# Projections of the first block as 2x2 block products with seven products, in a two-block f32 kernel on Trainium2

## What was changed

The pair of weight blocks of one projection slot (q with k, v0 with v1, z0 with z1), taken with the two halves of the 1024 features and the two halves of the tokens, becomes a 2x2 block product, computed with seven products of four matmuls each where eight halves-of-halves stood (two rows, two token halves, two feature halves). The sums of token blocks are made once (`tok_1`, `tok_2` on DVE, `tok_3`, `tok_4` on POOL); half of the blocks of hn are stored negated. The sums of weight blocks are made for each slot and head by six DMAs that POOL issues (two copies, three accumulating ones, and a later accumulating one). Products 6, 7, 3, 4 are added to a bank that still holds an earlier product. ACT takes out products 1, 6, 5, 4 and DVE adds or subtracts products 2, 7, 3 to what ACT wrote. The scaled copy for the convolution and the silu of z are then separate ACT instructions on whole rows. Two memsets move from DVE to POOL, and the scaling of hn is done in 16 halves instead of 8 rows. The rest of the diff renumbers semaphores and buffers.

```diff
-        SCAN_SIDE = ("v1a", "v1b", "z0a", "z0b", "z1a", "z1b")
-        LAST_SIDE = ("z1a", "z1b", "w1a", "w1b")
+        ORDER7 = "1265734"
+        BY_ACT, BY_DVE = "1654", "273"
+        KHB = KD // 2
+        GAPS = tuple("Q" + y for y in ORDER7) + tuple("V" + y for y in ORDER7[0:5])
+        LAST_GAPS = tuple("Z" + y for y in ORDER7[0:4])
+        SCAN_SIDE = tuple("V" + y for y in ORDER7[5:]) + tuple("Z" + y for y in ORDER7)
+        LAST_SIDE = tuple("Z" + y for y in ORDER7[4:]) + ("w1a", "w1b")
...
+            if nxt:
+                big_ = [(GAPS[g], i + 1, 0, KHB)]       # one product, four matmuls, in each of 12 places
...
+        tok_b12, tok_nb11, tok_b21, tok_nb22 = hn[:, 0:KHB, HALF:L], hn[:, 0:KHB, 0:HALF], hn[:, KHB:KD, 0:HALF], hn[:, KHB:KD, HALF:L]
...
-            def dense(name, n, ks=range(KD)):
+            def product(name, n, ks=range(KHB)):
+                x, y = name
+                a11, a12, a21, a22 = quarters(x)
+                w, tok, sum_ = {"1": (a11, tok_nb11, None), "2": (a12, tok_b21, None), "6": (sum_2, tok_2, "ws2"), "5": (sum_1, tok_1, "ws1"),
+                                "7": (a21, tok_3, "ws3"), "3": (a12, tok_nb22, "ws4"), "4": (a22, tok_4, None)}[y]
...
+                    if sum_:
+                        pe.wait_ge(*up(sum_, 16 * (TRIO_NO[x, n] + 1)))
...
+                    ins = mm(o, w[:, k * P:(k + 1) * P], tok[:, k, :], start=(k == 0 and y in "125"), stop=(k == KHB - 1), skip_group_check=y in "6734")
...
-                todo = [(x, k) for x in scan_side(i) for k in range(EARLY if x[0] in EARLY_ROWS else KD)]
+                todo = [(x, k) for x in scan_side(i) for k in range(EARLY if x[0] in EARLY_ROWS else KHB)]
                 def fill(j):
                     for (name, of), k in todo[len(todo) * j // 24:len(todo) * (j + 1) // 24]:
...
+        @block.gpsimd
+            def sums(x, n):
+                g = TRIO_NO[x, n]
+                a11, a12, a21, a22 = quarters(x)
+                last = TRIOS[g - 1] if g > 0 else None
+                pool.wait_ge(*up(SLOT_SEM[x], 32 * (n + 1)))
+                if last:
+                    pool.wait_ge(*up("side_mm", side_no(last[0] + "5", last[1])))
+                G.dma_start(sum_1, a22).then_inc(s["wc1"], 16)
+                G.dma_start(sum_2, a11).then_inc(s["wc2"], 16)
+                pool.wait_ge(*up("wc1", 16 * (g + 1)))
+                G.dma_start(sum_1, a21, accum_op=ALU.add).then_inc(s["ws1"], 16)
+                pool.wait_ge(*up("ws1", 16 * (g + 1)))
+                pool.wait_ge(*up("wc2", 16 * (g + 1)))
+                G.dma_start(sum_2, sum_1, accum_op=ALU.add).then_inc(s["ws2"], 16)
+                G.dma_start(a21, a11, accum_op=ALU.add).then_inc(s["ws3"], 16)
+            def late_sum(x, n):
+                g = TRIO_NO[x, n]
+                a12 = quarters(x)[1]
+                pool.wait_ge(*up("ws2", 16 * (g + 1)))
+                pool.wait_ge(*up("side_mm", side_no(x + "2", n)))
+                G.dma_start(a12, sum_2, accum_op=ALU.add).then_inc(s["ws4"], 16)
...
+            G.tensor_tensor(tok_3, tok_b12, tok_nb22, ALU.add).then_inc(s["tpl"], 1)
+            G.tensor_tensor(tok_4, tok_b21, tok_2, ALU.subtract).then_inc(s["tpl"], 1)
+            G.memset(T64, 0.0).then_inc(s["tpl"], 1)
+            G.memset(Ub[1], 0.0).then_inc(s["tpl"], 1)
...
+            def evict(name, n):                          # ACT: products 1, 6, 5, 4
+                row, b = {"1": (0, 0), "6": (0, 1), "5": (1, 1), "4": (1, 0)}[y]
+                A(whole(x, row)[:, b * HALF:(b + 1) * HALF], src, ACT.Silu if name == "Z4" else ACT.Copy,
+                  scale=-1.0 if y in "16" else 1.0).then_inc(s["ap"], 1)
...
+            def combine(name, n):                        # DVE: products 2, 7, 3
+                dve.wait_ge(*up("side_mm", side_no(name, n)))
+                dve.wait_ge(*up("ap", AP_NO[x + {"2": "1", "7": "5", "3": "6"}[y], n]))
+                row, b = {"2": (0, 0), "7": (1, 1), "3": (0, 1)}[y]
+                o = whole(x, row)[:, b * HALF:(b + 1) * HALF]
+                V.tensor_tensor(o, o, PS[:, side_bank(name, n), 0:HALF], ALU.subtract if y == "3" else ALU.add)\
+                    .then_inc(s["dp"], 1)
...
+                    if l > 1 and nxt:                    # invert, DVE
+                        combine("Q" + "_273"[l - 1], n)
                     pairs(i, l)
...
+                    if c == 2:                           # scan, DVE
+                        normalise(n)
+                        combine("Z2", i)
+                    if c == 4:
+                        pair_mask(0, n)
+                        pair_matrix(n)
+                        combine("Z7", i)
+                    if c == 5:
+                        combine("Z3", i)
                 if nxt:
                     start_inverse(n)
...
-    nc = _bacc.Bacc("TRN2", target_bir_lowering=False, num_devices=1)
+    nc = _bacc.Bacc("TRN2", target_bir_lowering=False, num_devices=1, dynamic_dma_scratch_size=1024)
```

More of the change, by code:

```diff
@@ L154 @@
 assert _at == P
-GDN_SIDES = 189
+GDN_EVS = 93
 REUSED = {
@@ L347, in two_blocks @@
         EARLY_ROWS = ("w0a", "w0b", "w1a", "w1b")
-        LAST_SIDE = ("z1a", "z1b", "w1a", "w1b")
+        ORDER7 = "1265734"
+        BY_ACT, BY_DVE = "1654", "273"
+        PRODUCTS = tuple(x + y for x in "QVZ" for y in ORDER7)
+        KHB = KD // 2
[3 more added lines that the diff above has]
+        LAST_SIDE = tuple("Z" + y for y in ORDER7[4:]) + ("w1a", "w1b")
@@ L352, in beside @@
         def beside(i, l, part):
             nxt = i + 1 < QK_HEADS
[L354 to L359, removed]
+            g = 2 * (l - 1) + part
             own = lambda name: [(name, i, 0, 1)]
@@ L361, in beside @@
             out = lambda name: [(name, i - 1, 0, 1)] if i > 0 else []
[L362 to L367, removed]
+            if nxt:
+                big_ = [(GAPS[g], i + 1, 0, KHB)]
+            elif g < 8:
+                big_ = [(EARLY_ROWS[g // 4], i, 3 * (g % 4), 3 * (g % 4) + 3)]
+            else:
+                big_ = [(LAST_GAPS[g - 8], i, 0, KHB)]
@@ L369, in scan_side @@
+            first = {(6, 0): own("m2")}
+            last = {(1, 0): own("v0na"), (1, 1): out("ms") + own("m0") + own("v0nb"), (2, 0): own("v1na"),
+                    (2, 1): own("v1nb"), (3, 0): own("m1"), (3, 1): own("mt") if i == FOLDS[0] else [],
+                    (4, 0): own("kna"), (4, 1): own("knb")}
+            return first.get((l, part), []) + big_ + last.get((l, part), [])
         def scan_side(i):
@@ L385, in two_blocks @@
         SIDES = len(SIDE)
-        assert SIDES == GDN_SIDES
         NUMBER = {x: k + 1 for k, x in enumerate(SIDE)}
+        EV_NO = {x: k + 1 for k, x in enumerate(x for x in SIDE if x[0] not in PRODUCTS)}
+        AP_NO = {x: k + 1 for k, x in enumerate(x for x in SIDE if x[0] in PRODUCTS and x[0][1] in BY_ACT)}
+        DP_NO = {x: k + 1 for k, x in enumerate(x for x in SIDE if x[0] in PRODUCTS and x[0][1] in BY_DVE)}
+        TRIOS = [(x[0][0], x[1]) for x in SIDE if x[0] in PRODUCTS and x[0][1] == "1"]
+        TRIO_NO = {x: k for k, x in enumerate(TRIOS)}
+        assert len(EV_NO) == GDN_EVS, len(EV_NO)
         BANK = {}
@@ L392, in two_blocks @@
                 BANK[x_] = {"g0a": 2, "g0b": 3, "g1a": 0, "g1b": 1}[x_[0]]
-            elif k_ < SMALL0 or x_[0] in DENSE + EARLY_ROWS or x_[0] in OUT_MEANS and x_[1] == QK_HEADS - 1:
+            elif x_[0] in PRODUCTS + EARLY_ROWS or x_[0] in OUT_MEANS and x_[1] == QK_HEADS - 1:
                 BANK[x_] = 6 + dense_ % 2
@@ L415, in before, with weights, quarters, whole @@
             return SIDE[k] if k >= 0 else None
+        def weights(k, row):
+            return slot[k][:, row * 8 * P:(row + 1) * 8 * P]
+        tok_b12, tok_nb11, tok_b21, tok_nb22 = hn[:, 0:KHB, HALF:L], hn[:, 0:KHB, 0:HALF], hn[:, KHB:KD, 0:HALF], hn[:, KHB:KD, HALF:L]
+        tok_1, tok_2, tok_4 = (tsum[:, k * KHB * HALF:(k + 1) * KHB * HALF].rearrange("p (k n) -> p k n", k=KHB) for k in range(3))
+        tok_3 = tok_b12
+        sum_1, sum_2 = wsum[:, 0:KHB * P], wsum[:, KHB * P:2 * KHB * P]
+        TRIO = {"Q": 0, "V": 1, "Z": 2}
+        SLOT_SEM = {"Q": "s0", "V": "s1", "Z": "s2"}
+        def quarters(x):
+            k = TRIO[x]
+            return [weights(k, r)[:, c * KHB * P:(c + 1) * KHB * P] for r in range(2) for c in range(2)]
+        def whole(x, row):
+            if x == "Z":
+                return act6[:, 4 + row, :]
+            return pre[row][:, 3:3 + L]
         def gate_no(name):
@@ L2801, in _ @@
                 for h in range(2):
-                    ins = mm(PS[g:g + 32, 4 + h, 0:HALF], wba[:, k, :], hn[:, k, h * HALF:(h + 1) * HALF], start=(k < 4),
+                    w = nwba if (k < KHB) == (h == 0) else wba
+                    ins = mm(PS[g:g + 32, 4 + h, 0:HALF], w[:, k, :], hn[:, k, h * HALF:(h + 1) * HALF], start=(k < 4),
                              stop=(k >= 4))
@@ L2957, in item @@
                     modulate(name, n)
```

(149 more changed lines are left out.)

174 lines of the change are left out of this document (100 added, 74 removed).

## What the kernel has to compute

```
proj = h @ w_in                      # h: (528, 1024); q, k: 8 heads of 128, v, z: 16 heads of 128
qkv = silu(causal_depthwise_conv(qkv, conv_w))      # four taps along the tokens
q, k = l2norm(q) * 128**-0.5, l2norm(k)
o = gated_delta_rule_chunked(q, k, v, beta, g)      # a triangular inverse per chunk, then a scan over chunks
o = rmsnorm(o, out_norm) * silu(z)
return o @ w_out
```

## Baseline

| what | value |
| --- | --- |
| time, median of 3 runs | 2085.92 us (2085.92 to 2088.01) |
| the profiled execution: span, its own time | 2085.4 us |
| PE busy | 2041.3 us (98%) |
| PE weight load busy | 1567.7 us (75%) |
| DVE busy | 1058.9 us (51%) |
| ACT busy | 627.5 us (30%) |
| POOL busy | 0.2 us (0%) |
| mean granted TensorE clock | 0.997 of full speed |
| dense projections of the mixer, first and last start | 36.2 and 670.3 us |
| in the 40 slices, DMA engines busy | 0.0 to 0.5, mostly 0.2 to 0.4 |

### Profiler output for the unedited kernel

How to read it: one execution, slowest core, us unless ns; L and a number is a source line. 1 busy time by engine, 2 the same in 40 slices (tenths; PEclk the granted TensorE clock), 3 DMA queues, 4 the chain that set the end, 5 groups by cost and what they waited for, 6 DMA issues and landing times.

```text
span 2085.4 us, 37531 instructions
## 1 busy us (share of the span) xinstructions
PE 2041.3 (98%) x16287; PEld 1567.7 (75%) x16287; DVE 1058.9 (51%) x2149; ACT 627.5 (30%) x1279; POOL 0.2 (0%) x4
## 2 busy tenths in 40 slices
PE   7999999999999999999999999999999999999999
PEld 5787887887887887666766484765675688888888
DVE  3555565565564124656555036642476564466522
ACT  3433233233241123344443134322455220000000
POOL 0000000000000000000000000000000000000000
PEclk9999999999999999999999999999999999999999
DMA  5324324324233421121122321111100224232230
GB/s 191 95 82 131 108 87 125 106 83 123 85 92 93 102 95 44 33 66 33 33 74 61 82 66 61 43 43 40 39 23 5 77 65 132 81 101 81 70 118 21
DMA packets 204077, 161.02 MB, mean 77 GB/s; under 512 B 16960, under 2 KB 198778, under 8 KB 203530
## 3 DMA queue, kind: packets, MB, share of 16 engines
q1 hardware_dynamic: 203914, 158.63, 25.6%
HBM read 154.26 MB, written 4.35 MB: 76 GB/s over the span
## 4 chain that ended last, share of the span: by engine, by line
PE 93%; DVE 4%; ACT 1%; issue 1%; DMA 1%; SPq 0%; DVEq 0%; ACTq 0%
PE PS L2840 17%; PE PS L2055 13%; PE PS L2065 6%; PE PS L929 5%; PE PS L1805 4%; PE PS L869 3%; PE PS L1807 3%; PE PS L491 3%; PE PS L1810 3%; PE PS L1980 2%; PE PS L468 2%; PE PS L998 2%; PE PS L911 2%; PE PS L912 2%; PE PS L2975 1%; PE PS L2987 1%
## 5 line engine op out<-in xcount | busy, mean ns | idle before, releaser
L2840 PE MATMUL PS<-hn_all,ring 128*128 128x264 f32 x1536 | 396.7, 394 | 0.0
L2840 PEld LDWEIGHTS PS<-hn_all,ring 128*128 128x128 f32 x1536 | 277.9, 190 | 46.2 <-issue 3.7
L929 PE MATMUL PS<-big,ring 128*128 128x256 f32 (+1 forms) x384 | 111.9, 450 | 0.0
L929 PEld LDWEIGHTS PS<-big,ring 128*128 128x128 f32 x384 | 72.6, 190 | 35.6 <-issue 28.9
L1805 PE MATMUL PS<-ring,hn_all 128*128 128x256 f32 x384 | 88.0, 382 | 0.0
L2055 PE MATMUL PS<-scr 128*128 128x256 f32 x352 | 83.8, 380 | 1.0 <-DVE scr L2558 0.9
L2055 PE MATMUL PS<-hn_all,scr 128*128 128x256 f32 x352 | 83.3, 379 | 0.4 <-DVE hn_all L2566 0.4
L1805 PEld LDWEIGHTS PS<-ring,hn_all 128*128 128x128 f32 x384 | 71.3, 190 | 10.7 <-issue 0.8
L3446 DVE SCALAR_TENSOR_TENSOR scr<-scr,vecs 128x528 f32<-128x528 f32 x96 | 73.4, 764 | 8.2 <-ACT scr L3174 6.5
L2055 PEld LDWEIGHTS PS<-scr 128*128 128x128 f32 x352 | 66.6, 190 | 11.0 <-DVE scr L2558 2.1
L2055 PEld LDWEIGHTS PS<-hn_all,scr 128*128 128x128 f32 x352 | 66.8, 190 | 9.9 <-DVE hn_all L2566 0.8
(11 more groups left out here) (525 smaller groups left out, 3841.7 us busy)
## 6 DMA issues: line engine op xcount, KB each, us to landing
ring<-in_w_mod SPq DMA_DIRECT2D x24, 1024.0 KB, 6.3
ring<-in_gdn_w_in SPq DMA_DIRECT2D x16, 1024.0 KB, 6.7
ring<-in_w_in SPq DMA_DIRECT2D x12, 1024.0 KB, 5.4
hn_all<-in_w_ffn_in SPq DMA_DIRECT2D x22, 512.0 KB, 5.2
ring<-in_w_ffn_in SPq DMA_DIRECT2D x22, 512.0 KB, 5.2
ring<-in_gdn_w_in SPq DMA_DIRECT2D x16, 512.0 KB, 5.0
ring<-in_gdn_w_out SPq DMA_DIRECT2D x8, 1024.0 KB, 7.8
ring<-in_mla_w_in SPq DMA_DIRECT2D x8, 1024.0 KB, 5.4
```

The lines of the kernel that those rows point to most:

```text
L929: ins = mm(PS[:, MOUT[j % 2], x], wslot(m % 4, P, 16)[:, k, :], oq[:, k, x], start=(k == 0), stop=(k == 15))
L2840: ins = mm(o, wslot(slot_, 256)[:, k, m * P:(m + 1) * P], hn[:, k, b * HALF:(b + 1) * HALF], start=(k == 0), stop=(k == KD - 1))
```

## Timing with the edit

Run time went up by 1.0%.

The changed kernel took 2106.36 us (median of 4 runs, 2100.87 to 2118.56) against 2086.14 us before (median of 4 runs): a ratio of 1.0101, 95% interval 1.0074 to 1.0127. It is slower by 1%, about 20 us, and its runs spread more. The profiled execution took 2100.87 us with a span of 2098.9 us, 13.5 us over the span of before. It is the fastest of the four, so its trace shows less of the loss than the median has.

What follows compares the result with a forecast made beforehand. PE was taken as the bound, never resting through the eight heads. Of 42.8 us removed, 8 us in seven heads plus 4 us net at the start and end gave a 12 us gain: 2074 us, range 2056 to 2102.

Steps and rivals of the forecast that it cites:

- a gain of 8 us in seven heads: Scan in seven heads: 5.35 us of matmuls removed a head, 1.2 us of it left after losses, 8 us in all.
- Through the eight heads PE never rests: All eight heads: PE runs without a gap, so fewer dense matmuls shorten the kernel except where they hid a wait; 42.8 us removed.
- The scan gives back most: Scan in seven heads: 12 matmuls, 5.35 us a head, removed; exposed waits for DVE leave 1.2 us a head.
- only one matmul is left behind the first of a step: Scan steps: DVE's part had no slack behind two matmuls; with one, 0.45 us lost in five steps, 2.2 us a head.
- DVE's matrix work meets a faster PE: Scan after step 4: PE some 0.9 us earlier and a combination added on DVE, about 1 us lost.
- at the start of the next inverse: Start of the next inverse: it comes behind another combination and three more adds on DVE, about 1 us lost.
- The sums should just be in time: Before product 6: three DMAs in series take 12 to 15 us; five to six inverse places give 15 to 19 us.
- The other side: Accumulating DMAs take 8 us, the chain 24; PE waits some 6 us once or twice a head: 2125 us; slower 0.24.
- 4 us net gained at the start and end: Start and last head: about 5 us of matmuls removed, 4 us net gained.

## Review

### Why the prediction was wrong

It forecast 2074 us, faster; measured were 2106 us, slower than 2086. The main cause of the slowdown is the traffic of the DMAs that add up the weight blocks. With these DMAs alone left out the changed kernel took 0.9967 of the time of the kernel before (it gained 7 us), with them 1.0101; and added to the kernel before, with nothing waiting for them, they took it from 2088 to 2107 us. They delay PE's own fetches of instructions: PE's stops for which the profile shows no cause are 14.2 us in the changed kernel, 15.9 us in the kernel before with the DMAs added, and 3.8 and 4.3 us where the DMAs are absent (the kernel before, and the changed one without the sums). Each of these stops ends 1.2 to 1.8 us after the end of a 16 KB packet of instructions.

Forecast was a gain of 8 us in seven heads and of 4 us at the start and end. In the profiled execution the seven heads took 11.7 us longer (18.5 more in the inverses, 6.8 less in the scans) and the start and end 1.8 us longer. With the sums' DMAs left out the seven heads gained 6.5 us, close to the 8 forecast.

- **Through the eight heads PE never rests, so what is removed there counts.** Right for the kernel before (4.1 us of waits from 100 to 690 us), and 192 records of 0.223 us are 42.8 us; the records did go.
- **The scan gives back most.** Right in mechanism and nearly in size. Forecast was a loss of 4.2 us a head: 2.2 because only one matmul is left behind the first of a step, about 1 where DVE's matrix work meets a faster PE, about 1 at the start of the next inverse. Measured: the stretch from the second step to the next inverse lost 4.46 us of matmuls and became 0.96 us shorter, so 3.5 us came back, 24.5 us in seven heads. With two matmuls put back into that place by taking one from another, the stretch fell by 1.01 us a head and that place stopped waiting in 26 of 40 steps. The wait for DVE in that place was 14.6 us in all. At the start of the next inverse PE waited 0.5 us a head where about 1 was forecast. Together 4.0 us a head came back, against 4.2 forecast.
- **The sums should just be in time, so they cost nothing.** This step failed. They were in time: the three DMAs in series took a median of 10.3 us from the first issue to the last landing (12 to 15 were forecast, the longest took 21.3), and PE waited for them 1.5 us, in three places. But the forecast asked only whether somebody waits for the DMAs, and not what else uses the same 16 engines. They took 27.5% of the engines' time between 100 and 700 us on top of SP's 33.7%, weight loads of 512 KB landed in 6.5 us where the same loads took 5.5 without the sums, and PE's instructions, too, come by DMA. The inverse, where PE issues up to 72 small matmuls in 0.9 us and so goes through its instructions fastest, was priced at no loss; its seven stretches lost 24.7 us, of which 18.2 us went when the DMAs were taken out.
- **The other side was named for another reason.** The forecast had accumulating DMAs of 8 us and PE waiting some 6 us once or twice a head for the chain, which gave 2125 us. The accumulating DMAs landed in 3.3 to 4.8 us (medians by kind), the chain was seldom waited for, and the time was lost all the same.
- **4 us net gained at the start and end.** The start was mis-sized: forecast a gain, measured 5.4 us later at the first inverse; the last head and the rest took 3.6 us less. Of the 5.4 us, 1.5 come from the scaling of hn in halves (first dense matmul 38.17 less 12.35 us of waiting for input, against 36.25 less 11.89), about 2.6 us from a wait for ACT behind a DVE that POOL held up (below), and the rest from a stretch at half clock and small waits.
- **The clock.** From the first dense matmul to the last head the granted clock was at half (1.2 GHz) for one stretch of 3.41 us before, at 75.7 us, and for five after, at 46.5, 80.6, 87.5, 166.0 and 346.9 us. Before four of them PE had stood still for 1.2 to 2.6 us and had run again for less than 1 us; at the fifth it stood as the clock fell. Eight dense records held PE for 3.25 and 3.61 us in two of them (347.50 to 350.75, 165.73 to 169.34) where they take 1.9 to 2.0: 1.3 to 1.7 us more. Without the sums the last two were absent. So part of what the stops cost lies behind them. What makes the clock fall was not tried by itself. The three executions of the changed kernel that were not profiled had a mean clock of 0.993, 0.992 and 0.989 where the profiled one had 0.994, and the slowest, 2118.56 us, had the lowest.

So the 20 us are 7 us gained and some 28 us (22 to 34 by the intervals) lost to the sums. How the traffic delays a fetch stays open. The fetches' own packets are about as long as before (means of 1.11 us after and 1.07 before), so the delay lies ahead of them: with the DMAs added to the kernel before, the packets of instructions start 0.65 us later on average against PE's place in its program. The trace does not record when a fetch is asked for.

### What to carry to other kernels

Work moved from a busy engine to DMAs is not free when nobody waits for them: add up the time that they hold the DMA engines beside what is there already, and look at the stretches with the most instructions per microsecond, since those need their own fetches in time. An accumulating DMA holds the engines for more than twice as long as a copy of the same bytes here (six copies took 14.2% of their time, two copies and four adds 26.5%), and the price rose faster than the load: 3 to 5 us for 14 to 15% more, 19 us for 26.5%. And before filler matmuls are removed, ask of each place what it covers: here 24.5 of 31.2 us taken from most of the scan had only hidden DVE's part.

### What the runs showed of the hardware

**PE's instructions come later beside data DMAs.** The kernel before with six DMAs of POOL per slot, for which nothing waits, had 15.9 us of stops of PE, up to 3.4 us for one, against 3.8 us without. Its 16 KB packets of instructions started 0.65 us later on average against PE's place in its program, and up to 3.2 us.

**POOL's adds in SBUF hold DVE up.** POOL adds token blocks near the start of the changed kernel, DVE works on small tiles meanwhile. Timelines of POOL and DVE in the changed kernel, then of DVE in the kernel before:

```profile
38.73 3.24 POOL L3198 TENSOR_TENSOR hn_all<-hn_all 128x1056 f32<-128x1056 f32 x1
41.94 2.40 POOL L3200 TENSOR_TENSOR tsum<-hn_all,tsum 128x1056 f32<-128x1056 f32 x1
```

```profile
40.67 0.25 DVE L3571 TENSOR_TENSOR scr<-PS,scr 88x96 f32<-88x96 f32 x1 [0.95 <-ACT scr L3245]
40.96 1.08 DVE L3573 TENSOR_SCALAR scr<-scr 88x96 f32<-88x96 f32 x1
42.07 2.38 DVE L3574 TENSOR_TENSOR scr<-scr 88x96 f32<-88x96 f32 x1
```

```profile
39.04 0.21 DVE L3426 TENSOR_SCALAR scr<-scr 88x96 f32<-88x96 f32 x1
39.28 0.26 DVE L3427 TENSOR_TENSOR scr<-scr 88x96 f32<-88x96 f32 x1
```

The last two instructions of the changed kernel took 1.08 and 2.38 us in place of 0.21 and 0.26, and ended at 42.04 and 44.45 us, within 0.15 us behind the ends of POOL's two adds (41.97 and 44.34). ACT, and then PE at 45.59, came late by it. The Trainium skill, in "SBUF — State Buffer", section "Who interferes with whom", says that DVE and GpSimd share a pair of ports that one instruction holds to its end while the other blocks, for DVE instructions in a two-port mode or, beside a GpSimd instruction that reads SBUF, with two inputs in SBUF. With that the trace agrees for the second instruction, which has two inputs in SBUF, and for the one at 40.67, which has one of its two in PSUM and took only 0.25 us beside the same add; whether the one at 40.96, with one input, ran in a two-port mode the trace does not say. In all it is 3.0 us more in two instructions. The changed kernel without the DMAs of the sums has the same two adds, and there they took 1.07 and 2.38 us, so it is not those DMAs. No run without the adds was made.

**The time of a small DMA of POOL.** The Trainium skill, in "DMA: Bandwidth & Descriptors", section "Anatomy of one DMA — SWDGE (gpsimd) path", gives a fixed part of about 2.0 us and bytes over 436 GB/s, which for 256 KB would be an estimate of 2.6 us. The run with plain copies agrees, a median of 2.6 us to landing (2.3 to 3.5 by place in the chain); with accumulating adds among them it was 4.0 us in the same kernel, which that fit does not cover.
